# Two blocks of weights on un-normed tiles behind each inner norm of a two-layer trunk

## The chip, the cores and the metric

The kernel runs on one core of a Trainium2 chip. The metric is device time in microseconds (us) of one execution. Three timed runs of the kernel before gave 1371.25, 1375.25 and 1370.87 us, median 1371.25. The core has a matmul engine (TensorE, PE in the profile; its weight loads are PEld), a vector engine (VectorE, DVE), a scalar engine for activations (ScalarE, ACT), GpSimd (POOL) and SyncE (SP), which here issues the loads of weights. Each engine takes its own list of instructions in order, and semaphores tie the lists together: an instruction that waits holds up everything behind it on its engine.

## The reference

A decoder trunk of two layers over 512 tokens of width 1024, in float32. Each layer has a mixer and a SwiGLU FFN with 2816 hidden columns; the mixer of layer 0 is a gated DeltaNet beside an S5 state-space layer, that of layer 1 a stick-breaking attention over 8 heads. Ahead of each of the four stands a norm that is modulated by the conditioning vector c:

```python
for i in range(DEPTH):
    mod = (c_act @ ada_w[i] + ada_b[i])[:, None, :]
    sh_m, sc_m, gt_m, sh_f, sc_f, gt_f = jnp.split(mod, 6, axis=-1)
    hn = rms_norm(h, norm_mix_w[i]) * (1.0 + sc_m) + sh_m
    y = even_mixer(hn, ...) if i % 2 == 0 else odd_mixer(hn, ...)
    h = h + gt_m * y
    hn = rms_norm(h, norm_ffn_w[i]) * (1.0 + sc_f) + sh_f
    h = h + gt_f * swiglu(hn, ffn_w_in[i], ffn_w_out[i])
return rms_norm(h, final_norm_w)
```

with `rms_norm(x, w) = x * rsqrt(mean(x*x) + 1e-6) * w` over the 1024 channels of a token, and `swiglu = (silu(gate) * up) @ w_out`. The first product behind a norm is therefore W applied to (h * s * r + t), where s (scale) and t (shift) belong to a channel and r, the norm's factor, to a token.

## The kernel before

Activations lie with channels on the 128 partitions and the 512 tokens along them, so h is 8 tiles of 128x512, and a block of 128 output channels is one bank of 128x512. Precision is kept by splitting: each number is a rounded high part and a low part that is the rest, and `pass3` (L487) makes every product three matmuls (high by high, low by high, high by low). A block over 8 tiles is 24 matmuls. A slot of weights holds two blocks. SP loads it raw, ACT writes the rounded copy (`hi`, L1321, `whi`), DVE subtracts (`lo`, L1776, L1779, `wlo`), and PE starts the slot when `lo` is done (`slot_ready`). There are two slots' worth of room, used in turn.

The norms are numbered n = 0 to 3. The three inner ones are n = 1 (ahead of FFN 0), n = 2 (ahead of the attention) and n = 3 (ahead of FFN 1). Around each of them the work runs like this:

- PE finishes the 8 output blocks of the mixer or FFN. Behind each, DVE adds it to h (`residual`, L2154; L2340 ahead of n = 3), ACT squares the new tile (L1361), and DVE adds the square to `sq_sum` (L1774, L2331). Between them DVE splits weights (`lo`) and, ahead of n = 1, adds up a part of layer 0's modulation (`ada0_tile`, L1758, L1761).
- Norm: PE sums over channels by ones-matmuls of one column (`norm`, L547 to L553), ACT takes a root of 128x4 (L1251), DVE the reciprocal of 128x4 (L1788) and four diagonal matrices (L1790), and PE spreads r over the partitions with them (L562). For n = 2, PE also sums 16 columns of modulation (L495) ahead of that.
- For each tile DVE forms h * s * r (L1796), ACT adds the shift and rounds (L1340, `hn_hi`), DVE takes the low part (L1801, `hn_lo`). `as_tiles_come` (L526) lets PE run two blocks tile by tile as `hn_lo` comes.

In FFN 0, `hidden_tiles` (L2179) works on each pair of hidden blocks: ACT the Silu (L1552), DVE the product (L2186), then DVE `lo` of the slot after the next, then ACT and DVE the split of the result. In the first of these steps DVE also runs four more `ada0_tile`, and PE reads their sum in the next blocks (`hidden_blocks(1, 0, gate_part)`); in the others DVE adds up layer 1's modulation (L2197).

Since a slot holds two blocks, they run in pairs. The third pair behind n = 1 and n = 3 is `hidden_blocks(1, 0)`, and behind n = 2 it is the value projection (`project`), whose two blocks are made of matmuls of 256 columns.

Of the kernel before, what the change touches and what calls it, by code (L numbers as in the profile page):

```python
# [15 lines left out]
F32 = mybir.dt.float32  # L16
# [6 lines left out]
P = 128  # L23
T = 512
# [23 lines left out]
B_FF1 = B_OUT1 + 12  # L48
# [27 lines left out]
def trunk(nc, x, c, ada_w, ada_b, norm_mix_w, norm_ffn_w, ffn_w_in, ffn_w_out, hy_w_in, hy_conv_w,  # L76
# [4 lines left out]
    with ctx:  # L81
# [13 lines left out]

        ff_hi = at("ff_hi", 96, [P, 12, T], F32R)
# [100 lines left out]
        cst = small("cst", [P, 2])  # L197
        ss, rstd = small("ss", [P, TT]), small("rstd", [P, TT])
# [17 lines left out]
        assert base + cursor[0] * KB <= nc.sbuf_usable_end, cursor  # L216
        EPS_C, ONE_C = cst[:, 0:1], cst[:, 1:2]

        TAP_BANKS, W_BANKS = (1, 7, 4, 5), (5, 7, 4)
        CONV, NMIX, NFFN, NFIN, GLUB, HNW = 0, 48, 64, 80, 88, 92  # L220
# [8 lines left out]
        def sem(name):  # L229
# [17 lines left out]
        ba_rows, ba_copied = sem("ba_rows_summed"), sem("ba_rows_copied")  # L247
# [8 lines left out]
        sd_done, diag_done, rb_done = sem("norm_root_ready"), sem("norm_diag_ready"), sem("norm_rows_ready")  # L256
# [25 lines left out]
        qk_sq, qk_sum, q_cols, k_cols, k_root_done = (sem(n) for n in (  # L282
            "qk_squares", "qk_squares_summed", "q_columns", "k_columns", "k_root"))
# [16 lines left out]
        pw0_done, neg_a_done = sem("power_zero_set"), sem("decay_rates_ready")  # L300
        sb_abs, cons_r = sem("sb_abs"), sem("rounded_constants")
        g_abs, g_ln, beta_done, o_red, oz_done, glu_hi = (sem(n) for n in (
            "decay_input_abs", "softplus_log", "beta_ready", "o_squares_summed", "o_gated", "glu_product_hi"))
# [23 lines left out]
        def ada_steps(eng, layer, n_f, body):  # L327

            if layer == 0:  # L330
                body(0, False)
                with eng.Fori(1, 5) as i:
                    body(i, True)
                if n_f > 10:
                    body(5, False)
            else:
                with eng.Fori(0, n_f // 2) as i:
                    body(i, False)
# [5 lines left out]
        def _(sp):  # L344
# [91 lines left out]
            def ffn(layer, slot):  # L436

                first = 0
                for half, n_f in enumerate(HALVES):
                    def in_slots(i):  # L440
                        for s in range(2):

                            sp.wait_ge(lo_done, slot + 2 * i + s - 1)
                            dst = raw[s][:, :].rearrange("p (k two m) -> p k two m", k=KT, two=2)
                            for two in range(2):
                                src = ffn_w_in[layer][:, bass.ds(two * F + (first + s) * P + i * 256, P)]
                                sp.dma_start(dst[:, :, two, :], src.rearrange("(k p) m -> p k m", p=P))\
                                  .then_inc(raw_in[s], 16)
# [5 lines left out]
                    with sp.Fori(0, 2) as i:  # L454
                        for s in range(4):
                            load_slot(slot + 4 * i + s, s % 2,
                                      cols(rows, 512 * i + 128 * s, k=n_f, width=P)(s % 2))
# [2089 lines left out]
```

## Time and profile before

| | |
|---|---|
| timed runs | 1371.25, 1375.25, 1370.87 us; median 1371.25 us |
| profiled execution, first to last instruction (span) | 1373.9 us |
| PE busy | 1314.5 us (96%) |
| DVE busy | 727.4 us (53%) |
| ACT busy | 508.1 us (37%) |
| granted TensorE clock, mean | 0.976 |
| chain that ended last | PE 87%, DVE 7%, ACT 3%, issue 2% |

The profile gives no time of the profiled execution beside its span. The span lies 2.65 us above the median of the timed runs and 1.35 us below the slowest of them. The page says what is busy on average; the chain says what followed what. A wait of PE is found in its own list of waits and on the timeline, where each row that waited names in brackets how long and for which instruction. The granted clock of a stretch stands in the windows' PEclk column, as a share of the full 2.4 GHz; 0.50 is the lower level, 1.2 GHz.

### The profile page before, as it was taken

To read this page: it belongs to the slowest core of one execution; us is meant where nothing else is said; L and a number is where in the kernel's file an instruction comes from. 1 tells how busy PE (TensorE), PEld (TensorE's weight loads), DVE (VectorE), ACT (ScalarE), POOL (GpSimd) and SP (SyncE) were. 2 spreads that over 40 slices of the span, in tenths; PEclk is the share of its full clock that TensorE was granted. 3 is DMA by queue.
4 is the path that set the end of the run, shared out by engine and by line. 5 is a ranking of instruction groups with operands and counts; after the bars stand their busy time and mean duration, and the time that the engine had idled before them with its cause. 6 is when DMAs were issued, how large, how long until landed. Compare 5 with 4: busy or idle time off the path is not lost.

```text
span 1373.9 us, 18750 instructions
## 1 busy us (share of the span) xinstructions
PE 1314.5 (96%) x7439; PEld 1094.6 (80%) x7439; DVE 727.4 (53%) x838; ACT 508.1 (37%) x596; POOL 138.4 (10%) x226
## 2 busy tenths in 40 slices
PE   5899999899899999999999999999999999999997
PEld 3578888888778888888877888887778888888886
DVE  3889767466766642346645365455563333333353
ACT  7344642343322221132323375575432231222232
POOL 4207986000000000000000000000000000000000
PEclk9999999999999999999998999999999999999999
DMA  9484643406267743437423211211233323433122
GB/s 339 132 139 142 187 128 84 104 1 215 62 201 243 228 155 91 123 112 252 152 83 106 93 62 62 85 46 54 80 96 100 92 69 92 116 107 105 58 81 76
DMA packets 201545, 163.24 MB, mean 119 GB/s; under 512 B 25421, under 2 KB 191530, under 8 KB 199434
## 3 DMA queue, kind: packets, MB, share of 16 engines
q1 hardware_dynamic: 198256, 136.24, 34.2%
q0 software_dynamic: 2720, 25.99, 5.4%
q8 instruction: 46, 0.75, 0.2%
q10 hardware_dynamic: 506, 0.12, 0.0%
q14 instruction: 17, 0.14, 0.0%
HBM read 157.21 MB, written 4.19 MB: 117 GB/s over the span
## 4 chain that ended last, share of the span: by engine, by line
PE 87%; DVE 7%; ACT 3%; issue 2%; DMA 0%; ACTq 0%; DVEq 0%
PE banks L489 25%; PE banks L490 24%; PE banks L491 24%; PE banks L785 2%; PE banks L1148 1%; PE banks L1110 1%; PE banks L495 1%; PE banks L587 1%; PE banks L775 1%; PE banks L833 1%; DVE wlo L1779 1%; PE banks L707 0%; DVE tmp L1884 0%; PE banks L596 0%; DVE hn_lo L1888 0%
## 5 line engine op out<-in xcount | busy, mean ns | idle before, releaser
L489 PE MATMUL banks<-hn_hi,whi 128*128 128x512 f32 x992 | 394.0, 397 | 13.0 <-DVE hn_lo L1801 7.4
L490 PE MATMUL banks<-hn_lo,whi 128*128 128x512 f32 x992 | 390.1, 393 | 0.0
L491 PE MATMUL banks<-hn_hi,wlo 128*128 128x512 f32 x992 | 389.8, 393 | 0.0
L1779 DVE TENSOR_TENSOR wlo<-raw,whi 128x2048 fp32r<-128x2048 f32 (+3 forms) x110 | 234.0, 2130 | 124.0 <-ACT whi L1332 60.0
L1332 ACT ACTIVATE whi<-raw 128x2048 fp32r<-128x2048 f32 (+1 forms) x66 | 123.1, 1866 | 314.9 <-PE banks L491 314.8
L489 PEld LDWEIGHTS banks<-hn_hi,whi 128*128 128x128 f32 x992 | 188.8, 190 | 53.9 <-issue 11.7
L491 PEld LDWEIGHTS banks<-hn_hi,wlo 128*128 128x128 f32 x992 | 188.7, 190 | 39.9
L490 PEld LDWEIGHTS banks<-hn_lo,whi 128*128 128x128 f32 x992 | 188.9, 190 | 38.2
L489 PE MATMUL banks<-ff_hi,whi 128*128 128x512 f32 x416 | 165.7, 398 | 2.4 <-DVE ada_acc L2197 1.6
L491 PE MATMUL banks<-ff_hi,wlo 128*128 128x512 f32 x416 | 162.2, 390 | 0.0
L490 PE MATMUL banks<-ff_lo,whi 128*128 128x512 f32 x416 | 162.1, 390 | 0.0
L2186 DVE TENSOR_TENSOR tmp<-tmp,banks 128x512 f32<-128x512 f32 x44 | 30.3, 688 | 206.4 <-PE banks L491 206.4
L2154 DVE SCALAR_TENSOR_TENSOR h<-banks,mod,h 128x512 f32<-128x512 f32 (+1 forms) x46 | 34.5, 749 | 130.7 <-PE banks L491 130.7
L489 PEld LDWEIGHTS banks<-ff_hi,whi 128*128 128x128 f32 x416 | 78.2, 188 | 18.2 <-issue 3.2
L491 PEld LDWEIGHTS banks<-ff_hi,wlo 128*128 128x128 f32 x416 | 78.1, 188 | 16.5
L490 PEld LDWEIGHTS banks<-ff_lo,whi 128*128 128x128 f32 x416 | 78.3, 188 | 14.7
L1552 ACT ACTIVATE tmp<-banks 128x512 f32<-128x512 f32 x44 | 26.3, 598 | 130.6 <-PE banks L491 130.6
L1326 ACT ACTIVATE whi<-raw 128x2048 fp32r<-128x2048 f32 (+3 forms) x40 | 64.0, 1606 | 7.2 <-PE banks L491 7.2
L2197 DVE SCALAR_TENSOR_TENSOR ada_acc<-ada_in,c_act,ada_acc 128x3072 f32<-128x3072 f32 x16 | 54.6, 3412 | 0.0
L2523 POOL DMA_DIRECT2D ada_in<-in_ada_w_dram x16 | 8.5, 533 | 408.5 <-DVE ada_acc L2197 262.5
L1361 ACT ACTIVATE sq<-h 128x512 f32<-128x512 f32 x24 | 15.1, 629 | 74.1 <-DVE h L2154 74.1
L1761 DVE SCALAR_TENSOR_TENSOR ada_acc<-ada_in,c_act,ada_acc 128x1024 f32<-128x1024 f32 x21 | 31.4, 1493 | 14.8 <-DMA ada_in<-in_ada_w_dram 13.6
(471 smaller groups left out, 1634.0 us busy)
## 6 DMA issues: line engine op xcount, KB each, us to landing
raw<-in_ffn_w_in_dram SPq DMA_DIRECT2D x88, 512.0 KB, 4.9
ada_in<-in_ada_w_dram POOLq DMA_DIRECT2D x16, 1536.0 KB, 6.3
ada_in<-in_ada_w_dram SPq DMA_DIRECT2D x24, 512.0 KB, 4.3
raw<-in_ffn_w_out_dram SPq DMA_DIRECT2D x32, 384.0 KB, 3.7
raw<-in_sb_w_in_dram SPq DMA_DIRECT2D x24, 512.0 KB, 4.1
raw<-in_hy_w_in_dram SPq DMA_DIRECT2D x20, 512.0 KB, 6.0
raw<-in_ffn_w_out_dram SPq DMA_DIRECT2D x32, 320.0 KB, 3.4
ada_first<-in_ada_w_dram SPq DMA_DIRECT2D x8, 1024.0 KB, 14.3
```

Of the source, the lines that this page charges most:

```text
L489: pe.matmul(o, lh, rh, start=first, stop=False)
L490: pe.matmul(o, lh, rl, start=False, stop=False)
L491: return pe.matmul(o, ll, rh, start=False, stop=last)
L785: last = pe.matmul(bank[b][t:t + 64, 64 * c_:64 * c_ + 64], l(slice(t, t + 64), hd, c_), r(slice(t, t + 64), hd, c_), start=True, stop=True)
L1326: act.activation(whi[s][:, 0:width], raw[s][:, 0:width], ACT.Copy).then_inc(hi_done, 1)
L1332: act.activation(whi[s][:, 0:width], raw[s][:, 0:width], ACT.Copy).then_inc(hi_done, 1)
L1552: act.activation(tmp[0][:, :], bank[2 * s], ACT.Silu).then_inc(gate_act, 1)
L1761: STT(acc[:, :], src, c_act[:, t:t + 1], acc[:, :], MUL, ADD)\
L1779: TTO(wlo[s][:, 0:width], raw[s][:, 0:width], whi[s][:, 0:width].bitcast(F32), SUB)\
L2154: STT(h[:, m, :], bank[b], mod[:, bass.ds(gate + m, 1)], h[:, m, :], MUL, ADD)\
L2186: TTO(tmp[1][:, :], tmp[0][:, :], bank[2 * s + 1], MUL).then_inc(up_mul, 1)
L2197: STT(ada1_acc[:, :], ada1_in[s][:, :], c_act[:, bass.ds(i * 2 + (s - 2), 1)], ada1_acc[:, :], MUL, ADD).then_inc(ada_used, 1)
```

## The change

The first two blocks behind each inner norm now run on tiles without r. In the residual loops ACT writes h * s rounded (`scaled`) and DVE its low part (`scaled_lo_of`); `first_pair` multiplies the weights by these, and r is multiplied onto the result (`first_normed`). What the shift adds is the weights times t: DVE forms `shift_products` (8 instructions of 128x256), and two ones-matmuls sum them. The sum of squares is now two ones-matmuls of 512 columns into bank 6 behind the first tile (n = 1, 2) or the second (n = 3), so r comes out on every partition, and root and reciprocal are of 128x512. The next two blocks run as the normed tiles come; their slot's `lo` now stands among the norm's steps. Ahead of n = 3 the eight `scaled_lo_of` stand behind the last addition to `sq_sum`, and the last heads' output weights take one slot instead of two. In FFN 0 the memset of `ada1_acc` and the four `ada0_tile` move one step later, `gate_part` moves with them to `hidden_blocks(2, 1)`, and the first half's layer-1 modulation runs in steps 2 to 5 instead of 1 to 4; GpSimd's loads for it wait for one slot more. Some semaphores are merged.

```diff
+            def first_pair(slot, unit, n, pair, mods=(), sums_at=0):
+                slot_ready(slot)
...
+                pe.wait_ge(shift_done, n)
+                for two in range(2):
+                    pe.matmul(bank[4][:, two:two + 1], shift_acc[:, two * P:(two + 1) * P], ones[:, 0:1],
+                              start=True, stop=True)
+                for k in range(KT):
+                    pe.wait_ge(sc_done, 8 * (n - 1) + k + 1)
+                    for two in range(2):
+                        last = pass3(bank[pair[two]][:, :], mh[:, k, two, :], ml[:, k, two, :],
+                                     scaled_hi[n][:, k, :], scaled_lo[n][:, k, :], k == 0, k == KT - 1)
...
+                    if k == sums_at:
+                        pe.wait_ge(sq_added, 8 * n + 7)
+                        pe.matmul(bank[6], ones[:, :], sq_sum[:, :], start=True, stop=False)
+                        pe.wait_ge(sq_done, 8 * n)
+                        pe.matmul(bank[6], ones[:, :], last_sq[:, :], start=False, stop=True).then_inc(ss_done, 1)
+                    if k == sums_at + 1:
+                        for part in mods:
+                            for m in range(KT):
+                                last = mod_column(4, part, m, ada1_acc[:, (part % 3) * D:(part % 3 + 1) * D])
...
                     if half == 0:
-                        as_tiles_come(slot, unit, n, (0, 1), ...)
-                        hidden_blocks(0, 1)
+                        first_pair(slot, unit, n, (0, 1), sums_at=layer)
+                        as_tiles_come(slot + 1, unit + 2, n, (2, 3), halves)
...
             def norm_root(n):
                 act.wait_ge(ss_done, n + 1)
-                act.activation(rstd[:, :], bank[6][:, 0:TT], ACT.Sqrt, bias=EPS_C, scale=1.0 / D)
+                act.activation(rb, bank[6], ACT.Sqrt, bias=EPS_C, scale=1.0 / D).then_inc(sd_done, 1)
+            def scaled(n, m):
+                act.activation(scaled_hi[n][:, m, :], h[:, m, :], ACT.Copy, scale=n_scale[:, m:m + 1])
...
                 for m in range(KT):
                     square(unit + m + 1, n, m)
+                    scaled(n, m)
                     if m % 2 and m < KT - 1:
                         hi(slot + 2 + m // 2, (m // 2) % 2)
...
+            def scaled_lo_of(n, m):
+                dve.wait_ge(sc_hi_done, 8 * (n - 1) + m + 1)
+                STT(scaled_lo[n][:, m, :], h[:, m, :], n_scale[:, m:m + 1], scaled_hi[n][:, m, :].bitcast(F32),
+                    MUL, SUB).then_inc(sc_done, 1)
+            def shift_products(n, shift, slot):
+                step(TS(shift_acc, w_[:, 0, :], mod[:, shift:shift + 1], None, MUL))
+                for k in range(1, KT):
+                    last = STT(shift_acc, w_[:, k, :], mod[:, shift + k:shift + k + 1], shift_acc, MUL, ADD)
+                    if k < KT - 1:
+                        step(last)
+            def first_normed(unit, banks_of, scale):
+                dve.wait_ge(block_done, unit + 2)
+                step(TS(shift_bias[:, :], bank[4][:, 0:2], scale, None, MUL))
+                for two in range(2):
+                    TTO(tmp[two][:, :], bank[banks_of[two]], rb, MUL).then_inc(pair_normed, 1)
...
                 dve.wait_ge(sd_done, n + 1)
-                step(dve.reciprocal(rstd[:, :], rstd[:, :]))
-                for c_ in range(TT):
-                    TS(diag[:, c_, :], ident[:, :], rstd[:, c_:c_ + 1], None, MUL).then_inc(diag_done, 1)
-                dve.wait_ge(rb_done, n)
+                step(dve.reciprocal(rb, rb))
...
                     scaled(k)
                     if k >= 1:
                         rest(k - 1)
+                    if k == 2:
+                        lo(slot, slot % 2)
...
                     if m < KT - 1:
                         add_square(n, m)
+                    scaled_lo_of(n, m)
+                    if m == 5:
+                        shift_products(n, 24, slot + 4)
...
-            lo(72, 0)
-            norm(3, NFFN + 8, 72, 73)
+            for m in range(KT):
+                scaled_lo_of(3, m)
+            norm(3, 72, 72)
```

The order of VectorE's instructions at the end of the residual loop ahead of n = 1 and at the norm, first of the kernel before. `gate_acc` is the modulation's sum, `wlo` are low parts of weights.

```order
L2154 SCALAR_TENSOR_TENSOR h<-banks,mod,h 128x512
L1774 TENSOR_TENSOR sq_sum<-sq_sum,sq 128x512
L1779 TENSOR_TENSOR wlo_54<-raw_50,whi_52 128x2048
L2154 SCALAR_TENSOR_TENSOR h<-banks,mod,h 128x512
L1774 TENSOR_TENSOR sq_sum<-sq_sum,sq 128x512
L1761 SCALAR_TENSOR_TENSOR gate_acc<-gate_in_109,c_act,gate_acc 128x1024 x2
L2154 SCALAR_TENSOR_TENSOR h<-banks,mod,h 128x512
L1785 SCALAR_TENSOR_TENSOR n_scale<-mod,vb 128x8
L1788 RECIPROCAL rstd<-rstd 128x4
L1790 TENSOR_SCALAR diag<-ident,rstd 128x128 x4
```

The same place of the changed kernel, from the sixth tile's low part on. `gs_hi` and `gs_lo` are the two parts of the un-normed tiles, and `diag` is the store that first holds the shift's products and then r.

```order
L1818 SCALAR_TENSOR_TENSOR gs_lo<-h,n_scale,gs_hi 128x512
L1825 TENSOR_SCALAR diag<-raw_50,mod 128x256
L1827 SCALAR_TENSOR_TENSOR diag<-raw_50,mod,diag 128x256 x7
L1806 TENSOR_TENSOR wlo_54<-raw_50,whi_52 128x2048
L2207 SCALAR_TENSOR_TENSOR h<-banks,mod,h 128x512
L1801 TENSOR_TENSOR sq_sum<-sq_sum,sq 128x512
L1818 SCALAR_TENSOR_TENSOR gs_lo<-h,n_scale,gs_hi 128x512
L1788 SCALAR_TENSOR_TENSOR gate_acc<-gate_in_111,c_act,gate_acc 128x1024 x2
L2207 SCALAR_TENSOR_TENSOR h<-banks,mod,h 128x512
L1818 SCALAR_TENSOR_TENSOR gs_lo<-h,n_scale,gs_hi 128x512
L1843 RECIPROCAL diag<-diag 128x512
```

The shift's eight instructions stand ahead of the seventh tile's `lo`, each tile has one instruction more, and the reciprocal is of 512 columns instead of 4.

The order of VectorE's instructions ahead of n = 3, of the kernel before:

```order
L2340 SCALAR_TENSOR_TENSOR h<-banks,mod,h 128x512
L2331 TENSOR_TENSOR sq_sum<-sq_sum,sq 128x512
L1779 TENSOR_TENSOR wlo_54<-raw_50,whi_52 128x2048
L1785 SCALAR_TENSOR_TENSOR n_scale<-mod,vb 128x8
L1788 RECIPROCAL rstd<-rstd 128x4
L1790 TENSOR_SCALAR diag<-ident,rstd 128x128 x4
```

and of the changed kernel:

```order
L2418 SCALAR_TENSOR_TENSOR h<-banks,mod,h 128x512
L2410 TENSOR_TENSOR sq_sum<-sq_sum,sq 128x512
L1818 SCALAR_TENSOR_TENSOR hn_lo<-h,n_scale,hn_hi 128x512 x8
L1843 RECIPROCAL diag<-diag 128x512
L1848 SCALAR_TENSOR_TENSOR tmp_161<-h,n_scale,diag 128x512
```

The eight low parts of the un-normed tiles take the place of one `lo`, which now stands among the norm's steps behind them.

The order of PE's instructions at n = 1, of the kernel before (`mo` is the mixer's last input, `hn` the normed tiles):

```order
L491 MATMUL banks<-mo_hi,wlo_55 128x512
L547 MATMUL banks<-bd_lower,ones 128x4
L549 MATMUL banks<-ones,sq_sum 128x1 x4
L553 MATMUL banks<-ones,sq 128x1 x4
L562 MATMUL banks<-diag,ones 128x128 x4
L489 MATMUL banks<-hn_hi,whi_52 128x512
```

and of the changed kernel, from the last matmul of the first un-normed tile on:

```order
L486 MATMUL banks<-gs_hi,wlo_54 128x512
L561 MATMUL banks<-sq_sum,ones 128x512
L563 MATMUL banks<-sq,ones 128x512
L484 MATMUL banks<-gs_hi,whi_52 128x512
L485 MATMUL banks<-gs_lo,whi_52 128x512
```

Thirteen short sums and spreads in front of the blocks have become two long sums behind the first tile of the blocks.

## Rows read from the trace of the kernel before

**Rows 1.** The page's part 4: the chain that ended last, shares by engine and line

```profile
PE 87%; DVE 7%; ACT 3%; issue 2%; DMA 0%; ACTq 0%; DVEq 0%
```

**Rows 2.** PE's waits: waited for, us in total, times, longest

```profile
PE banks L489 <- DVE hn_lo L1801: 7.4, 3, 2.5
PE banks L495 <- DVE gate_acc L1761: 1.4, 1, 1.4
```

**Rows 3.** PE's timeline at n = 1: start, length, what, idle before

```profile
365.88 0.76 PE L489 MATMUL banks<-hn_hi,whi 128*128 128x512 f32 x1 [2.47 <-DVE hn_lo L1801]
370.28 0.43 PE L490 MATMUL banks<-hn_lo,whi 128*128 128x512 f32 x1
...
389.84 0.39 PE L489 MATMUL banks<-hn_hi,whi 128*128 128x512 f32 x1
390.07 0.39 PE L490 MATMUL banks<-hn_lo,whi 128*128 128x512 f32 x1
```

**Rows 4.** PE's timeline at n = 3

```profile
987.56 0.39 PE L491 MATMUL banks<-ff_hi,wlo 128*128 128x512 f32 x1
...
998.72 0.77 PE L489 MATMUL banks<-hn_hi,whi 128*128 128x512 f32 x1 [2.47 <-DVE hn_lo L1801]
...
1022.03 0.39 PE L489 MATMUL banks<-hn_hi,whi 128*128 128x512 f32 x1
```

**Rows 5.** Windows: stretch, length, busy us of PE, PEld, DVE, ACT, POOL, PEclk

```profile
...
358.57:365.88 7.31, 3.38 (x28) 3.05 (x26) 4.15 (x11) 4.17 (x6) 0.00 (x0) 0.84 0.04 9
...
395.70:397.50 1.80, 0.42 (x2) 0.00 (x0) 1.66 (x2) 0.38 (x1) 0.00 (x0) 1.00 0.94 271
...
987.80:990.40 2.60, 0.22 (x2) 0.08 (x1) 2.10 (x5) 1.70 (x4) 0.00 (x0) 1.00 0.03 9
990.40:994.20 3.80, 2.84 (x19) 2.76 (x19) 2.70 (x5) 1.83 (x3) 0.00 (x0) 0.65 0.05 15
...
998.72:1001.90 3.18, 3.18 (x8) 2.51 (x9) 3.11 (x5) 1.45 (x2) 0.00 (x0) 0.51 0.00 0
```

**Rows 6.** VectorE's groups by form: busy us, mean ns of one, idle before

```profile
L1788 DVE RECIPROCAL rstd<-rstd 128x4 f32<-128x4 f32 x3 | 0.5, 178 | 5.3 <-ACT rstd L1251 5.3
L2010 DVE RECIPROCAL k_gain<-k_root 128x16 f32<-128x16 f32 x1 | 0.3, 253 | 0.0
```

**Rows 7.** Groups by form of VectorE and ScalarE

```profile
L1779 DVE TENSOR_TENSOR wlo<-raw,whi 128x2048 fp32r<-128x2048 f32 x84 | 192.4, 2292 | 113.6 <-ACT whi L1332 55.7 <-ACT whi L1326 49.2 <-ACT whi L1314 8.7
L1801 DVE SCALAR_TENSOR_TENSOR hn_lo<-tmp,mod,hn_hi 128x512 fp32r<-128x512 f32 x24 | 17.9, 748 | 0.8
L2122 DVE SCALAR_TENSOR_TENSOR vn<-banks,k_minus,vn 128x128 f32<-128x128 f32 x12 | 4.2, 350 | 0.8
L1332 ACT ACTIVATE whi<-raw 128x2048 fp32r<-128x2048 f32 x58 | 111.2, 1918 | 261.5 <-PE banks L491 261.3
L1340 ACT ACTIVATE hn_hi<-tmp,mod 128x512 fp32r<-128x512 f32 x24 | 17.2, 723 | 21.8 <-DVE tmp L1796 21.8
```

**Rows 8.** VectorE's timeline ahead of n = 1

```profile
336.54 0.74 DVE L2154 SCALAR_TENSOR_TENSOR h<-banks,mod,h 128x512 f32<-128x512 f32 x1
337.98 0.69 DVE L1774 TENSOR_TENSOR sq_sum<-sq_sum,sq 128x512 f32<-128x512 f32 x1 [0.70 <-ACT sq L1361]
...
355.67 2.67 DVE L1761 SCALAR_TENSOR_TENSOR gate_acc<-gate_in,c_act,gate_acc 128x1024 f32<-128x1024 f32 x2
358.77 0.75 DVE L2154 SCALAR_TENSOR_TENSOR h<-banks,mod,h 128x512 f32<-128x512 f32 x1 [0.43 <-PE banks L491]
```

**Rows 9.** VectorE ahead of n = 2

```profile
735.40 0.75 DVE L2154 SCALAR_TENSOR_TENSOR h<-banks,mod,h 128x512 f32<-128x512 f32 x1 [2.69 <-PE banks L491]
```

**Rows 10.** PE at the value projection behind n = 2

```profile
775.83 0.28 PE L489 MATMUL banks<-whi,hn_hi 128*128 128x256 f32 x1
```

**Rows 11.** VectorE's last residual ahead of n = 3

```profile
988.93 0.74 DVE L2340 SCALAR_TENSOR_TENSOR h<-banks,mod,h 128x512 f32<-128x512 f32 x1
```

**Rows 12.** PE in the attention: four float32 matmuls of 512, 384, 256 and 128 columns

```profile
823.17 2.37 PE L1148 MATMUL banks<-w_b,sb_v 128*128 128x512 f32 x8
```

## What the change does to the time: the prediction

> **What bounds the kernel now.** I read the chain that ended last first: 87% of it is PE, and VectorE and ScalarE together are 10% [rows 1]. PE is busy nearly throughout, so an edit pays only where PE stands still or runs slowly. PE's own list of waits says where: the longest entry that the change touches is the matmul that waits for `hn_lo`, three times for 7.4 us, once behind each inner norm, and one wait of 1.4 us for `gate_acc` goes with it [rows 2]. Then I took the timeline at the norms. Such a wait is only the end of a longer piece. At n = 1 the chain is: last residual at 358.77, square, sums, root, reciprocal, diagonals, spread, scaling, split, first dense matmul at 365.88, 7.1 us in all [rows 3, 8]. At n = 3 the last dense matmul starts at 987.56 and the next at 998.72 [rows 4]. Last, the windows: in 358.57 to 365.88 the granted clock is 0.84 on average, and dense work that follows a norm begins at the lower level; at n = 3 it ran 3.18 us at 0.51, which is 1.6 us more than the same work at full clock [rows 5]. At n = 1 full clock is back at 370.28, 4.4 us after the start, so 2.2 us are lost there [rows 3].
>
> So the stretch from the last residual to the *third* pair of blocks is what decides. Its ends are fixed in both kernels by the same work: 24 matmuls a block, four blocks. I measure each norm by when that third pair starts: 389.84 at n = 1 [rows 3], 775.83 at n = 2 [rows 10], 1022.03 at n = 3 [rows 4].
>
> **What the new operations cost.** The reciprocal grows from 128x4 to 128x512. Four elements take 178 ns, sixteen 253 ns [rows 6]: 75 ns for 12 more, 6.25 ns each, so 178 + 508 x 6.25 = 3.35 us. The lower bound is any other VectorE instruction of that width, 0.75 us [rows 7]. 
> The two sums of 512 float32 columns: four float32 matmuls with 1280 columns take 2.37 us [rows 12], so 512 take 0.95. The two matmuls of one column for the shift I put at 0.5 us together. The shift's products are eight instructions of 128x256, each waiting for the one before. A form of 128x128 takes 0.35 us, one of 128x512 0.75 [rows 7], so 2.8 to 6.0 us; I take the middle of the widths, 0.5 each, 4.0. A scaled low part is like `hn_lo`, 0.67 from start to start (0.75 by its record); `scaled` on ScalarE is like L1340, 0.72, and so is the root of 128x512 [rows 7].
>
> **n = 1.** The residual loop becomes VectorE's. From residual to the addition of its square is 1.44 us [rows 8], then 0.61 for the addition and 0.67 for the new low part: 2.72 a tile. From the third tile (before at 336.54, now 0.6 later by one low part) to the eighth are five tiles, 13.6. Between them stand the split of slot 15, 3.35 (1.15 of it a wait, because its `hi` on ScalarE now stands behind `scaled`, the rest 2.2 of work), two `ada0_tile` at 2.05 and two more at 2.5 [rows 8], the shift's products at 4.0, and the split of slot 16 at 2.25 [rows 7]. Sum 27.75, so the last residual starts at 364.9 where it started at 358.77 [rows 8]. Before, the same instructions had slack there and PE set the pace; now 6.1 us are late.
>
> PE has slot 16 at about 359.75. Shift 0.5, first tile 1.4 (six matmuls at 0.23 [rows 3]), first sum 0.95: at 362.6 it stands and waits for the last square, which is ready at 366.3. That is 3.7 us of stall inside the pair meant to cover the norm. Then 0.95 for the sum with its tail 0.3, root 0.7, reciprocal 3.35, hops: r is there at X = 372.0. The first normed tile is there at X + 2.25, and the eighth six steps of 1.45 later (two instructions of 0.75, less the overlap of their records [rows 7]), with 0.85 for the last and 2.2 for the split of slot 17 between them: X + 14.0. PE needs 378 to 388.8 for the second pair and never waits long. But behind the eighth tile VectorE goes on one chain: memset 0.4, shift's bias 0.15, the first block times r 0.7, Silu 0.6, then `hi` of slot 18 1.92 on ScalarE, its `lo` 2.25, `ff_lo` 0.7 [rows 7]: 6.9 with the hops, so PE gets its third pair at X + 20.95 = 392.95. Before, that chain ran beside the second pair. It is 3.1 late, and a second stall of 4.1 us. The wait for `gate_acc` goes, since the sums now have a whole step more: -1.4 [rows 2]. Together **+1.7**.
>
> **n = 2.** PE's pace ahead of this norm covers the new low parts (VectorE waited 2.7 us for PE ahead of the seventh residual), but not the shift's products. From the seventh residual at 735.40 [rows 9] it is 2.7 to the end of its low part, 4.0 for the products and 2.3 for the split of slot 54, so PE starts at 744.5. Shift, first tile and sums 3.8 (no wait here, the last square is done by then), root 0.8, reciprocal 3.35: X = 752.45. The eighth normed tile at 766.5, memset and bias 0.55, two products 1.3, their copies on ScalarE to 769.1, `hi` 1.92, `lo` 2.25: the value projection at 773.3 instead of 775.83: **-2.5**.
>
> **n = 3.** The first residuals wait for PE, so the shift's products hide there; the last residual is 0.5 later than at 988.93 [rows 11], because the split of slot 71 is of 2048 instead of 1024 columns. Then come the addition and the first low part: PE starts at 991.5. Two tiles 2.7, sums 1.9, root 0.9 with hops, reciprocal 3.35: X = 1000.4, third pair at 1021.35 instead of 1022.03: **-0.7**. The eight low parts at 0.67 each stay ahead of PE's 1.4 a tile.
>
> Sum of the three: -1.5 us.
>
> **The clock.** At n = 3 the dense matmuls end near 988; the window to 990.4 is still granted 1.00, the next one, with short matmuls in it, 0.65 [rows 5]. PE now starts again at 991.5, about where it fell, so I take it to begin at the lower level again, +1.6 ahead of X [rows 5]. At n = 1 PE has worked only 3 of the 9 us before 366.3, and I take the second sum at half speed, +0.95; the rest of the loss there is covered by the second stall, for the chain on VectorE is what the third pair waits for. At n = 2 the stalls are 2.5 and 2.3 us, and I take nothing. Together +2.5, bounds 0 and three more falls at 1.6 to 2.2 each.
>
> The other edits I cost at nothing: FFN 0's modulation moves by one step of 96 matmuls, 22 us, and VectorE waits for PE in those steps, so it has room; merged semaphores and slot numbers move no work. If the modulation comes late at the end of the first half, it costs what the wait for `gate_acc` cost, 1.4.
>
> -1.5 + 2.5 = +1.0, 1374.9 against the profiled execution's span of 1373.9; that stands 2.65 above the median 1371.25, so against the median **1372.2 us**.
>
> **Rivals.**
> - *The second stall takes the clock too* (slower). PE waits 4.1, 2.3 and 4 us for the chain on VectorE behind the eighth tile; nothing covers slow matmuls after it. For it: at n = 3 less than 3.5 us of sparse work was enough. Against it: a stall of 1.4 us left 1.00 [rows 2, 5]. It decides if the chain keeps PE standing as long as at n = 3 ahead of the fall. Three falls at 1.8 are +5.4: 1377.6.
> - *The reciprocal is as wide operations are*, 0.75 us. X is 2.6 earlier at n = 1 and n = 3, and 2.4 counts at n = 2: 1364.6. Against it stand both rows of the operation itself.
> - *VectorE keeps pace at n = 1*: the shift's products and low parts fall into slack that I have not seen, and the last residual is back at 358.77. Then the third pair is 6.1 earlier: 1366.1. For it: VectorE waited 0.43 us for PE even at the eighth residual of before [rows 8]. 
>
> **Chances.** My forecast 0.45, second stalls 0.25, cheap reciprocal 0.12, VectorE keeps pace 0.15, dear reciprocal 0.03. A measurement of this kernel tells about 0.3% from no change, which is 4.1 us: under 1367.1 is faster, over 1375.4 slower. The forecast's own range is 1367 to 1377 (shift's products at 2.8 or 6.0 at n = 1 and 2, one fall of clock more or none); most of it is within the bound. Faster 0.30, same 0.42, slower 0.28. The range for eight in ten is 1361 to 1379: its ends are the cheap reciprocal with the clock's 2.5 left out, and the second stalls with a part of the dearer products.
>
> **What would show it.** The reciprocal of 128x512 at 3.35 us in three rows. At n = 1 the last residual about 6 us later than before, PE waiting for the last square, and a wait of the third pair for `ff_lo` or `wlo` of about 4 us. At n = 2 and n = 3 only that second wait, and at n = 2 a start that waits for `wlo`. No wait for `gate_acc`. The PEclk column below 0.6 where PE starts again at n = 3. I would be wrong if the first pair ran without a stall at n = 1, or if PE found the third pair's slot ready: then the norm is covered, and the time falls by 10 us or more.

## The result and the profile after

The changed kernel takes 1378.88 us in the median of 9 runs (1375.49 to 1382.41), the kernel before 1372.71 in the median of its 9 (1370.58 to 1375.67). The ratio is 1.0045 with a 95% interval of 1.003 to 1.006: about 6 us slower, which is small but clear of noise. The forecast was 1372.2 and no change. The time lies just inside the prediction's range for eight in ten (1361 to 1379) and outside the forecast's own range (1367 to 1377), and it is over 1375.4, the prediction's bound for slower, which had a chance of 0.28.

The two profiled executions differ by much less, 1375.2 against 1373.9 us of span. That is misleading. The first residual ahead of n = 1 starts at 323.19 in the profile after and at 328.35 in the one before. Up to there the programs do the same work (the changed one has one more VectorE instruction of 0.16 us), but the execution before lost 5.2 us that the other did not. Part of it is an idle stretch of PE of 2.4 us at 260 for which the profile names no releaser. Most of the rest is the granted clock: between 250 and 320 the execution after was granted 1.00 throughout, the one before 0.66 from 260 to 265 and 0.77 from 285 to 300 (the execution after had a smaller fall, 0.83 from 240 to 250). In the eleven profiles of the changed kernel and its versions below, this first residual starts anywhere from 319.59 to 326.80. Windows of about the same work, before and after (columns as in [rows 5]; PEclk is the first of the last three numbers):

```profile
285.00:300.00 15.00, 14.23 (x121) 13.70 (x120) 13.27 (x19) 9.68 (x22) 0.00 (x0) 0.77 0.00 1
```

```profile
280.00:295.00 15.00, 14.06 (x218) 13.48 (x213) 14.74 (x26) 12.75 (x26) 0.00 (x0) 1.00 0.01 1
```

Now VectorE's timeline of the kernel before, then of the changed one:

```profile
328.35 0.75 DVE L2154 SCALAR_TENSOR_TENSOR h<-banks,mod,h 128x512 f32<-128x512 f32 x1 [4.10 <-PE banks L491]
```

```profile
323.19 0.75 DVE L2207 SCALAR_TENSOR_TENSOR h<-banks,mod,h 128x512 f32<-128x512 f32 x1 [4.03 <-PE banks L486]
...
348.32 0.35 DVE L1825 TENSOR_SCALAR diag<-raw,mod 128x256 f32<-128x256 f32 x1
348.70 3.61 DVE L1827 SCALAR_TENSOR_TENSOR diag<-raw,mod,diag 128x256 f32<-128x256 f32 x7
...
359.75 0.75 DVE L2207 SCALAR_TENSOR_TENSOR h<-banks,mod,h 128x512 f32<-128x512 f32 x1
...
364.11 3.35 DVE L1843 RECIPROCAL diag<-diag 128x512 f32<-128x512 f32 x1 [1.55 <-ACT diag L1251]
```

From that first residual to the end it is 1045.55 us before and 1052.01 after: 6.5 longer, which is what the timed runs show. So I compare from there. The rows also answer to [rows 8]: the shift's products take 3.96 us, the last residual comes 36.6 us after the first instead of 30.4, and the reciprocal of 128x512 takes 3.35 where that of 128x4 took 0.18 [rows 6].

The page's chain, against [rows 1], has VectorE at 13% instead of 7%:

```profile
PE 80%; DVE 13%; ACT 4%; issue 2%; DMA 0%; ACTq 0%; DVEq 0%
```

PE's waits after, against [rows 2]. Waiting for `hn_lo` behind the norm has become waiting for low parts of weights and for `ff_lo`:

```profile
PE banks L484 <- DVE wlo L1806: 8.0, 4, 3.3
PE banks L484 <- DVE ff_lo L2253: 6.7, 2, 3.6
PE banks L563 <- ACT sq L1372: 3.5, 1, 3.5
PE banks L484 <- DVE hn_lo L1818: 3.0, 1, 3.0
PE banks L548 <- DVE wlo L1806: 2.7, 2, 2.3
```

PE's timeline after, the waiting rows at n = 1 (first two), n = 2 (next two) and n = 3 (last three); the last row of each norm is the third pair of blocks, against [rows 3, 4, 10]:

```profile
361.21 2.07 PE L563 MATMUL banks<-sq,ones 128*128 128x512 f32 x2 [3.46 <-ACT sq L1372]
...
388.50 0.47 PE L484 MATMUL banks<-hn_hi,whi 128*128 128x512 f32 x1 [3.09 <-DVE ff_lo L2253]
...
741.98 0.78 PE L548 MATMUL banks<-ones,diag 128*128 128x1 f32 x4 [2.34 <-DVE wlo L1806]
...
772.85 0.54 PE L484 MATMUL banks<-whi,hn_hi 128*128 128x256 f32 x1 [3.28 <-DVE wlo L1806]
...
990.09 0.50 PE L484 MATMUL banks<-hn_hi,whi 128*128 128x512 f32 x1 [3.00 <-DVE hn_lo L1818]
...
1006.70 0.50 PE L484 MATMUL banks<-hn_hi,whi 128*128 128x512 f32 x1 [2.08 <-DVE wlo L1806]
...
1021.55 0.50 PE L484 MATMUL banks<-hn_hi,whi 128*128 128x512 f32 x1 [3.63 <-DVE ff_lo L2253]
```

The windows of these places, but for the first stalls at n = 1 and n = 3:

```profile
385.40:388.50 3.10, 0.01 (x1) 0.03 (x1) 2.90 (x3) 2.82 (x4) 0.00 (x0) 1.00 0.00 0
388.50:391.00 2.50, 2.50 (x11) 2.10 (x12) 2.50 (x2) 0.63 (x1) 0.00 (x0) 1.00 0.69 198
...
739.60:742.00 2.40, 0.06 (x2) 0.05 (x1) 2.40 (x3) 0.00 (x0) 0.00 (x0) 1.00 0.00 0
742.00:744.00 2.00, 2.00 (x7) 1.76 (x8) 0.69 (x2) 1.42 (x3) 0.00 (x0) 0.55 0.29 87
744.00:747.40 3.40, 3.40 (x9) 2.08 (x8) 0.60 (x1) 0.77 (x2) 0.00 (x0) 0.76 0.76 262
...
769.50:772.85 3.35, 0.07 (x2) 0.00 (x1) 2.29 (x1) 3.35 (x4) 0.00 (x0) 1.00 0.00 0
772.85:776.20 3.35, 3.35 (x16) 3.35 (x17) 2.29 (x1) 0.38 (x1) 0.00 (x0) 0.51 0.62 190
...
1017.90:1021.55 3.65, 0.02 (x1) 0.00 (x1) 2.89 (x2) 3.46 (x4) 0.00 (x0) 1.00 0.00 0
1021.55:1025.50 3.95, 3.95 (x10) 3.16 (x11) 3.49 (x3) 0.63 (x1) 0.00 (x0) 0.57 0.82 236
```

In these windows the clock is still granted in full while PE stands, and where it falls it does so as PE starts again or within the first matmuls. The second stall left it alone at n = 1; at n = 2 and n = 3 it fell. It can also fall earlier: in the first stall of n = 1 it was granted 0.80 from 358.00 to 361.21, where PE still stood, and 0.50 from there to 364.00.

The 6.5 us by stretch, each the difference of two lengths in the two profiles:

| stretch | before | after | difference | forecast |
|---|---|---|---|---|
| first to last residual, n = 1 | 30.42 | 36.56 | +6.1 | +6.1 |
| to the third pair, n = 1 | 31.07 | 28.75 | -2.3 | -2.1 |
| to the wait for `ada_acc` in FFN 0's second half, at 690.42 and 687.97 | 300.58 | 299.47 | -1.1 | -1.4 |
| to the value projection, n = 2 | 85.41 | 84.88 | -0.5 | -2.5 |
| to the start of the last dense matmul ahead of n = 3, at 987.56 and 985.98 | 211.73 | 213.13 | +1.4 | 0 |
| to the third pair, n = 3 | 34.47 | 35.57 | +1.1 | +0.9 |
| to the end | 351.87 | 353.65 | +1.8 | 0 |

The three rows that miss by more than 1 us hold one fall of the clock each: at 742, at 773 and at 1021.6.

### The profile page after: what moved, and what is told of

Its sections match the earlier page's. It is cut to its first block, busy times and chain, and to the rows that moved or that the text cites. A ratio compares the mean times of both kernels' runs of the same rounds, so it can differ in the third digit from the quotient of the medians.

```text
span 1375.2 us, 18717 instructions
## 1 busy us (share of the span) xinstructions
PE 1310.1 (95%) x7385; PEld 1085.2 (79%) x7385; DVE 765.0 (56%) x882; ACT 523.7 (38%) x619; POOL 138.7 (10%) x226
## 4 chain that ended last, share of the span: by engine, by line
PE 80%; DVE 13%; ACT 4%; issue 2%; DMA 0%; ACTq 0%; DVEq 0%
PE banks L484 23%; PE banks L486 22%; PE banks L485 22%; DVE wlo L1806 2%; PE banks L790 2%; PE banks L1150 1%; DVE tmp L1848 1%; PE banks L1112 1%; DVE hn_lo L1853 1%; PE banks L490 1%; DVE diag L1843 1%; PE banks L592 1%; PE banks L837 1%; DVE h L2207 1%; ACT whi L1338 1%
## 5 line engine op out<-in xcount | busy, mean ns | idle before, releaser
L484 PE MATMUL banks<-hn_hi,whi 128*128 128x512 f32 x976 | 387.8, 397 | 17.3 <-DVE ff_lo L2253 6.7
L486 PE MATMUL banks<-hn_hi,wlo 128*128 128x512 f32 x976 | 383.6, 393 | 0.0
L485 PE MATMUL banks<-hn_lo,whi 128*128 128x512 f32 x976 | 383.4, 393 | 0.0
L484 PEld LDWEIGHTS banks<-hn_hi,whi 128*128 128x128 f32 x976 | 185.3, 190 | 57.7 <-DVE wlo L1806 8.1
L486 PEld LDWEIGHTS banks<-hn_hi,wlo 128*128 128x128 f32 x976 | 185.2, 190 | 39.4
L485 PEld LDWEIGHTS banks<-hn_lo,whi 128*128 128x128 f32 x976 | 185.4, 190 | 37.8 <-issue 0.5
L484 PE MATMUL banks<-whi,hn_hi 128*128 128x256 f32 x128 | 37.3, 291 | 3.3 <-DVE wlo L1806 3.3
```

The lines of the kernel that those rows point to most:

```text
L484: pe.matmul(o, lh, rh, start=first, stop=False)
L485: pe.matmul(o, lh, rl, start=False, stop=False)
L486: return pe.matmul(o, ll, rh, start=False, stop=last)
```

## The experiments

All times are medians of the kernel's runs; ratios are against the kernel before, which ran beside them at 1372.7 to 1373.7. The changed kernel's ratio is 1.0045. Differences from the changed kernel are differences of medians. In the diffs, `keep_busy(b, count, k)` is new and runs `count` float32 matmuls of 512 columns into bank `b`, which nobody reads then; `k` is the tile of h that they multiply, 7 if none is given. Each profile is of one execution.

**Filling the second stalls**

```diff
                         as_tiles_come(slot + 1, unit + 2, n, (2, 3), halves)
+                        pe.wait_ge(sd_done, n + 1)
+                        keep_busy(6, 3 if n == 1 else 3)
...
             as_tiles_come(55, B_SB, 2, PROJECT_BANKS[2:4], halves, free=(0, 0))
+            pe.wait_ge(sd_done, 3)
+            keep_busy(6, 3)
```

> The changed kernel, and behind the second pair of blocks of each norm PE runs three float32 matmuls of 512 columns whose result nobody reads, while it waits for the third pair's slot (stalls of 3.1, 3.3 and 3.6 us after the change). Theory 'clock': the dense work behind the stalls at n = 2 and n = 3 starts at full clock, 1.65 and 1.75 us come back, nothing at n = 1 where the clock had not fallen: 3.4 us less than the changed kernel. Rival 'only VectorE's chain counts, the slow matmuls are hidden later': no difference, or up to 1 us more from the added matmuls.

Measured: 1375.99 (1371.93 to 1379.63), ratio 1.0026 (1.0014 to 1.0037): 2.9 less than the changed kernel, 3.4 expected. The windows of this run at the second stalls and behind them, n = 2 and n = 3:

```profile
769.70:773.00 3.30, 2.71 (x7) 0.92 (x5) 2.29 (x1) 3.30 (x4) 0.00 (x0) 1.00 0.00 0
773.00:776.00 3.00, 2.96 (x24) 2.96 (x25) 2.29 (x1) 0.42 (x1) 0.00 (x0) 1.00 0.54 165
1016.50:1020.10 3.60, 3.60 (x13) 2.07 (x11) 2.89 (x2) 3.54 (x4) 0.00 (x0) 1.00 0.00 0
1020.10:1024.00 3.90, 3.90 (x18) 3.13 (x17) 3.49 (x3) 0.63 (x1) 0.00 (x0) 1.00 0.84 243
```

The added matmuls do no useful work, yet what follows runs at 1.00 instead of 0.51 and 0.57. In the profile the stretch behind n = 2's stall is 1.5 us shorter than the changed kernel's and the one behind n = 3's 1.4, and the work in them is the same. So it is shown that the lower clock behind these two stalls cost that time, and that PE's standing brought it on.

**Filling all stalls**

```diff
+                if n == 2:
+                    keep_busy(6, 2, 0)
                 slot_ready(slot)
...
+                if n == 3:
+                    keep_busy(5, 3, 0)
                 for k in range(KT):
...
+                        if n == 1:
+                            keep_busy(5, 3, 0)
                         pe.wait_ge(sq_done, 8 * n)
...
```

(The second stalls are filled as before.)

> As the one before, and PE also runs such matmuls in the first stalls: three between the two sums at n = 1 (stall 3.5), two ahead of the first pair at n = 2 (2.3), three ahead of it at n = 3 (3.0). Theory 'clock': the sums and the first tiles run at full clock, so the reciprocal starts 1 us earlier at n = 1, 1.5 at n = 2, 2 at n = 3, together with the second stalls 7.9 us less than the changed kernel. Rival: at most the 3.4 of the other run, because the reciprocal's start is set by VectorE's low parts.

Measured: 1370.39, ratio 0.9983 (0.997 to 0.9997): 8.5 less than the changed kernel, 7.9 expected. From the first residual to the end it is 1045.19 us, 6.8 less, against 1045.55 in the kernel before. So filling gives back as much as the change lost: without these falls the changed kernel is as fast as the kernel before with its own. About 2.4 us of the 6.8 are the falls that the forecast had counted (0.75 at n = 1, 1.6 at n = 3), and 4.5 lie in the three rows of the table that miss (1.6, 1.5 and 1.4).

**Splitting the second pair's slot ahead of the reciprocal**

```diff
-                hi_half(slot, 0)
+                if n == 3:
+                    hi(slot, slot % 2)
                 norm_root(n)
-                hi_half(slot, 1).then_inc(hi_done, 1)
...
                 dve.wait_ge(ns_done, n + 1)
+                lo(slot, slot % 2)
                 dve.wait_ge(sd_done, n + 1)
                 step(dve.reciprocal(rb, rb))
...
-                    if k == 2:
-                        lo(slot, slot % 2)
```

(ScalarE's rounding of that slot, `hi`, moves ahead of the root; for n = 1 and n = 2 it goes into the residual loops, in lines that are left out here.)

> The changed kernel, but the second pair's slot is split ahead of the reciprocal, while VectorE waits for the sums, instead of between the normed tiles; ScalarE's half of it goes ahead of the root in one piece. Theory 'VectorE's chain from the reciprocal to the third pair sets the end': 2.2 us leave that chain at each norm, 0.7 of it is given back at n = 1 and n = 3 where the wait for the root is shorter than the split; 5.2 us less. If the second stalls then are too short to take the clock, 3.4 more, 8.6 in all. Rival 'the second pair's tiles or PE set the end': less than 2 us.

Measured: 1371.58, ratio 0.9989 (0.9973 to 1.0006): 7.3 less than the changed kernel, between the two values of the first theory. VectorE at n = 1 in this run:

```profile
364.80 2.28 DVE L1810 TENSOR_TENSOR wlo<-raw,whi 128x2048 fp32r<-128x2048 f32 x1
367.00 3.35 DVE L1848 RECIPROCAL diag<-diag 128x512 f32<-128x512 f32 x1
```

The split fills VectorE's wait for the root (1.55 us after the change); the reciprocal comes 4.9 us after the last residual instead of 4.4, and the third pair 27.2 instead of 28.75. At n = 1 that is 1.5. From the shift's two matmuls, where PE starts, it is 28.7 us to the value projection at n = 2 instead of 30.9, and 33.7 to the third pair at n = 3 instead of 35.05: together 5.1 us less, and 5.2 were worked out. The clock gave and took: at n = 2 the second stall is down to 1.07 us and 1.00 is granted behind it, at n = 3 it is 3.9 us and 0.50 is granted.

**The factor made narrow again**

```diff
-                        pe.matmul(bank[6], ones[:, :], sq_sum[:, :], start=True, stop=False)
+                        pe.matmul(bank[6][:, 0:TT], ones[:, :], bd_lower[:, 15:15 + 16 * TT:16], start=True, stop=False)
+                        for c_ in range(TT):
+                            pe.matmul(bank[6][:, c_:c_ + 1], sq_sum[:, c_ * P:(c_ + 1) * P],
+                                      ones[:, 0:1], start=False, stop=False)
...
-                step(dve.reciprocal(rb, rb))
+                step(dve.reciprocal(rstd[:, :], rstd[:, :]))
+                for c_ in range(TT):
+                    TS(diag[:, c_, :], ident[:, :], rstd[:, c_:c_ + 1], None, MUL).then_inc(shift_done, 1)
```

> The changed kernel with the norm's factor made as in the kernel before: sums in four columns, root and reciprocal of 128x4, four diagonals, spread by four matmuls behind the next tile; ScalarE copies the spread factor to where the first pair's product reads it. Theory 'the wide reciprocal and root cost 3 us a norm on the way to the third pair': 4.3 us of root, reciprocal and hops become about 2.3, and 3.3 to 6 us less over three norms. Rival 'the reciprocal hides behind PE's first pair': under 1 us.

Measured: 1374.27 (1368.58 to 1379.98), ratio 1.0013 (0.9996 to 1.003): 4.6 less than the changed kernel, but the profiled execution, which took 1378.11, shows nothing of it at n = 1. VectorE there:

```profile
363.89 0.18 DVE L1856 RECIPROCAL rstd<-rstd 128x4 f32<-128x4 f32 x1 [0.93 <-ACT rstd L1262]
364.11 0.87 DVE L1858 TENSOR_SCALAR diag<-ident,rstd 128x128 f32<-128x128 f32 x4
368.01 1.41 DVE L1864 SCALAR_TENSOR_TENSOR tmp<-h,n_scale,banks 128x512 f32<-128x512 f32 x2 [3.03 <-PE banks L573]
```

The diagonals are ready at 365, but PE spreads them behind a tile that it works through at the lower clock (0.50 from 364 to 368), and the scaling starts at 368.01, 7.8 us after the last residual, as with the wide reciprocal (367.50 - 359.75). So the short operations' 3 us became a wait for PE. The median is lower than the changed kernel's, but the runs spread over 11 us; where other executions gained, if they did, is not shown.

**Rounding the third pair's slot earlier as well**

```diff
                 norm_hi(n, shift, unit)
+                hi(slot + 1, (slot + 1) % 2)
...
-                            hi_at(slot + 2 + s, i, 2, (slot + s) % 2)
+                            if not (first and s == 0):
+                                hi_at(slot + 2 + s, i, 2, (slot + s) % 2)
...
-                if m % 2:
+                if m % 2 and m > 1:
                     next_hi(0, m // 2)
```

> The early split of the second pair's slot as in the run before, and ScalarE's rounding of the third pair's slot goes ahead of the first pair's Silu (FFNs) or copies (attention). Theory 'VectorE's chain from the reciprocal to the third pair sets the end': VectorE's waits of 1.0 us (n = 1, n = 3) and 2.4 us (n = 2) for that rounding go; at n = 2 only about 1 of it counts, as PE's wait there was down to 1.1. 3 us less than with the early split alone. Rival 'the end is set by PE's second pair': under 1 us.

Measured: 1370.16, ratio 0.9976 (0.9961 to 0.9991), 1.4 less than with the early split alone where 3 were expected; the intervals overlap. At n = 1 VectorE's wait of 0.98 us for the rounding is gone, but ScalarE's Silu now comes behind the rounding, and VectorE waits 1.27 us for it instead of 0.27: from the reciprocal's start to the third pair it is 22.2 us, as with the early split alone (22.3), and n = 3 is alike (22.2 in both). Only n = 2 gains, 21.1 us to the value projection instead of 22.6, and PE no longer waits there. At n = 3 the second stall is 3.83, and the clock falls behind it (0.71 from 1013.60 to 1017.00). So the theory holds at one norm of three: at the others ScalarE's order only replaces one wait with another.

**The same, all stalls filled**

> The same, with matmuls that nobody reads in all first and second stalls (3, 2, 3 and 2, 1, 2). Theory 'clock': the first stalls' losses of 1 + 1.5 + 2 us come back as they did in the run that filled all stalls, and what is left of the second ones: about 5 us less than without the filling, near 1364. Rival 'the two gains are one': no more than 2 us.

(The diffs are those of the filling, with counts 2, 1, 2 in the second stalls.) Measured: 1367.32, ratio 0.9962 (0.9946 to 0.9978): 2.8 less than unfilled, not 5. Behind two added matmuls 2.4 us of stall were left at n = 1 and 2.9 at n = 3. At n = 1 the window behind it was granted 0.60, at n = 3 1.00.

**Two of the modulation's tiles later**

```diff
-                    if m in (4, 6):
-                        for t in range(m - 4, m - 2):
+                    if m == 4:
+                        for t in range(2):
                             ada0_tile(5, t)
...
-                                for t in range(4 + 2 * s, 6 + 2 * s):
+                                for t in range(2 + 3 * s, 5 + 3 * s):
```

> The changed kernel with two of the modulation's tiles (2.5 us of VectorE) taken out of the residual loop ahead of n = 1 and added in the FFN's second step, where VectorE waits for PE. Theory 'VectorE's list sets the last residual at n = 1': the last residual, the reciprocal and the third pair there come 2.5 us earlier, 2.5 us less in all. Rival 'PE's first pair sets the reciprocal's start': under 0.7 us.

Measured: 1378.96, ratio 1.0043 (1.0027 to 1.0058): nothing. Yet the last residual came 33.95 us after the first instead of 36.56, and the third pair 61.98 instead of 65.31, 3.3 less. The windows of this run, at PE's first pair and at the second stall:

```profile
354.00:360.00 6.00, 4.77 (x20) 2.77 (x18) 4.59 (x5) 1.93 (x4) 0.00 (x0) 1.00 0.47 136
360.00:364.00 4.00, 4.00 (x16) 3.00 (x17) 2.57 (x2) 3.03 (x4) 0.00 (x0) 1.00 0.25 62
382.80:386.50 3.70, 0.01 (x1) 0.00 (x0) 2.89 (x2) 3.49 (x4) 0.00 (x0) 0.99 0.00 0
386.50:390.00 3.50, 3.43 (x9) 2.73 (x10) 3.44 (x3) 0.63 (x1) 0.00 (x0) 0.53 0.84 236
```

With the first stall cut to 0.9 us PE's first pair runs at full clock and ends earlier, so the second stall grows from 3.1 to 3.8, and the fall moves there, where nothing covers it: 1.6 us gone. Another 1.6 went at n = 2, where this execution's fall lasted longer than the changed kernel's: the reciprocal started 7.8 us after PE's start instead of 6.2. And 1.2 went at n = 3 in the same way, 12.0 us instead of 10.75. Why the falls at n = 2 and n = 3 lasted longer is not shown, nor whether they do in the other executions; the median, which gains nothing, would fit it.

**The kernel before, its norms' stalls filled**

```diff
+                if n == 3:
+                    pe.wait_ge(block_free, B_OUT1 + 10)
+                    keep_busy(5, 2, 0)
                 last_sq = sq_two[1] if n == 3 else sq
...
+                keep_busy(5, 1, 7)
                 for c_ in range(TT):
                     pe.wait_ge(diag_done, 4 * n + c_ - 2)
...
                 last.then_inc(rb_done, 1)
+                keep_busy(5, 2, 7)
```

> The kernel before with matmuls that nobody reads in the norms' stalls: one of 512 columns ahead of the spread, two behind it, and two ahead of the sums at n = 3. Theory 'clock': the dense work behind each norm begins at full clock, 2.2 + 2.3 + 1.6 us, less what the added matmuls delay (up to 0.5 a norm): 4 to 6 us less than the kernel before, near 1367. Rival 'the norm's chain, not the clock, is what costs': no difference.

Measured: 1371.55, ratio 0.9982 (0.997 to 0.9994): 1.2 less than the kernel before by the medians, 2.5 by the ratio, where 4 to 6 were expected. PE here:

```profile
361.31 3.13 PE L545 MATMUL banks<-h,ident 128*128 128x512 f32 x4
363.99 0.68 PE L489 MATMUL banks<-hn_hi,whi 128*128 128x512 f32 x1
364.50 0.39 PE L490 MATMUL banks<-hn_lo,whi 128*128 128x512 f32 x1
```

The dense work starts 0.5 later after the last residual (7.6 instead of 7.1) and runs at full clock at n = 1, but at n = 2 the clock is granted 0.50 from 744.69 to 748.24, from the first added matmul on. The dense work there starts 11.4 us after the last residual instead of 9.2, so what the full clock behind it gives is spent ahead of it. The same filling that served the changed kernel gains little in this one.

**The late tiles with all stalls filled; with the early split and rounding; and all together**

> The two late modulation tiles as in the run that gained nothing, and matmuls that nobody reads in all stalls (1, 2, 3 in the first ones, 4, 3, 4 in the second). Theory 'the 3.3 us won at n = 1 were given back by a clock that fell in the longer second stall': now they stay, 2 to 3 us less than with the filling alone (1370.4), near 1368. Rival 'VectorE's tiles cost in the FFN what they cost in the loop': as with the filling alone.

> Early split, early rounding and the late modulation tiles, no filling. By the chain alone 2.5 to 3.3 us less than without the late tiles (1370.2), near 1367; by theory 'clock' the second stall at n = 1 grows by the same amount as PE's first pair runs faster, the clock falls there, and about 1.6 of it goes again: near 1368.5.

> The same with matmuls that nobody reads in all stalls (1, 2, 3 and 4, 1, 5). Theory 'clock' with VectorE's chain: 2.5 us less than the filled version without the late tiles (1367.3) and up to 1.6 for the last second stalls at n = 1 and n = 3, where the clock had still fallen: 1363 to 1365, under both kernels.

Measured: 1370.29, ratio 0.9971 (0.9959 to 0.9984); 1368.99, ratio 0.9972 (0.996 to 0.9984); 1364.41 (1363.98 to 1366.5), ratio 0.9937 (0.9922 to 0.9952). By the timed runs the first two do not stand apart from their versions without the late tiles (0.9983 and 0.9976). The profile of the first shows the gain all the same: with the stalls filled it is 61.99 us from the first residual to the third pair at n = 1, with the filling alone 64.56, and of these 2.6 us nothing is lost further on (from the wait for `ada_acc` to the end 680.99 against 681.10). The timed medians, whose runs spread over 8 and 6 us, do not confirm it. In the second of them the clock falls as expected: PE stands 4.1 us at n = 1, and the window behind is granted 0.57.

The last one is faster than both kernels, by 0.6% than the kernel before and by 14.5 us than the changed one. Its windows at the stalls of n = 3 and behind them:

```profile
1008.00:1013.00 5.00, 4.65 (x12) 1.87 (x11) 3.64 (x4) 4.03 (x5) 0.00 (x0) 1.00 0.00 0
1013.00:1017.00 4.00, 4.00 (x18) 3.27 (x19) 3.41 (x3) 0.64 (x1) 0.00 (x0) 1.00 0.89 253
```

From the first residual to the end it is 1038.1 us, 13.9 less than the changed kernel. The late tiles, which gave nothing alone, are in this sum, but how much of it is theirs is not measured apart: against the filled split and rounding (1367.32) the medians differ by 2.9 us, and the filling differs too.

## Why the prediction was right or wrong

- *The reciprocal* was worked out at 3.35 us from two narrow rows and measured 3.35 in all three norms: a slope from 4 and 16 elements held at 512. The rival of a cheap wide operation falls, and so does the dear one.
- *The shift's products* at 4.0 measured 3.96. *VectorE sets the pace at n = 1*: forecast 27.75 us from the third to the eighth residual, measured 27.75 (332.00 to 359.75). The first stall was 3.46, forecast 3.7. The rival "VectorE keeps pace" falls.
- *The chain behind the reciprocal*: 20.95 us forecast; 21.0 at n = 1 (367.46 to 388.50). At n = 2 it was 21.3 to the value projection, forecast 20.85. The second stalls stood where they were forecast, 3.1, 3.3 and 3.6 us for 4.1, 2.3 and 4. At n = 3 PE had two more waits, which the prediction's signs do not list: 3.00 us for the first low part and 2.08 for the second pair's slot. The third pair was no later for the second of them, 20.95 us behind the reciprocal as forecast.
- *The wait for `gate_acc`* is gone; the stretch is 1.1 shorter, forecast 1.4.
- *The clock* is the step that was mis-sized. I took "at n = 2 ... nothing" and gave the second stalls to a rival. The runs show +2.0 to the value projection at n = 2, +1.4 behind its second stall and +1.8 behind that of n = 3, 5.2 us together. With all stalls filled 4.5 of them came back (1.6, 1.5 and 1.4); 0.5 of the first is the longer chain behind the reciprocal, and the last 0.2 us or so are not explained. That rival, with 5.4 us and 1377.6, is what happened in size, though one of its three falls (n = 1) was a different one (the start of n = 2). The rows would have let me see it: the window to 990.4 showed 1.00 behind 2.6 us of standing, but the next one, 0.65, was not dense [rows 5], so nothing there called a stall of 2.3 to 3.6 us harmless. The falls that the prediction did count, +0.95 at n = 1 and +1.6 at n = 3, came: filling gave back 0.75 and 1.6.
- *Against the median*: I added the difference of spans to the median. The profiled execution of before was among its kernel's slower ones, and that of after below its median, so the spans alone would have called the forecast of +1.0 exact (+1.3). That would have been luck: the 5.2 us that the execution before lost ahead of the change hide about as much as the three rows miss. The timed runs show +6.2. Of the 6.7 us between forecast and median, 1.5 are the kernel before itself, 1371.25 in three runs and 1372.71 in nine.

So "no change" failed in the main on the clock. The mechanism on VectorE and the places of the stalls were right, and the time lies within the wide range only because a rival for the clock had widened it.

What stays open is whether a given stall takes the clock. In the changed kernel those of 3.1 us at n = 1 and of 2.1 at n = 3 did not, and those of 2.3 and 3.3 at n = 2 did; with two matmuls in it, a rest of 2.4 at n = 1 did and one of 2.9 at n = 3 did not. What is shown is that filling a second stall to within 1.2 us kept it: in both filled versions of the changed kernel, with the late tiles, and in the last version 1.00 was granted behind each of them.

## What to carry to other kernels

Count an idle stretch of PE twice: once for its length, and once for the dense work behind it that may start at half the clock, about 1.5 us here. An edit that shortens one stall and lengthens the next can therefore give nothing although every step of it works. When edits that should add up do not, fill the stalls with matmuls that nobody reads and read the stretches of the profile again before judging them. And compare two profiles from the last event that the change cannot touch, never by their spans alone.

## What was not expected of the hardware

- The same program's executions differ by 7 us: the changed kernel ran from 1375.49 at a mean granted clock of 0.985 to 1382.41 at 0.980, and the narrow version from 1368.58 at 0.987 to 1379.98 at 0.976. Part of this lies ahead of the norms, in falls of the clock that come in one execution and not in another (0.77 against 1.00 over the same 15 us above). That filled stalls narrow it is not shown: the last version's five runs lie within 2.5 us, but the late tiles with all stalls filled spread over 8.3.
- At full clock a float32 matmul of 512 columns took 1.02 us by its row, and each one more behind it 0.86 (rows of one to five: 1.02, 1.88, 2.73, 3.59 and 4.45); 0.95 had been worked out from rows of mixed widths.
